# One ScalarE copy of two PSUM banks in the doubling levels of a chunked RWKV-7 recurrence

### What does this kernel compute?

```python
def step(s, inp):
    r_t, w_t, k_t, v_t, kk_t, a_t = inp
    sa = jnp.einsum('bhvk,bhk->bhv', s, -kk_t)
    s = (s * w_t[:, :, None, :]
         + sa[..., None] * (kk_t * a_t)[:, :, None, :]
         + v_t[..., None] * k_t[:, :, None, :])
    return s, jnp.einsum('bhvk,bhk->bhv', s, r_t)
...
s_final, o = lax.scan(step, s0, xs)          # 12 heads, 2048 prompt tokens, head size 64
```

### What was edited?

In levels 0 to 4, for groups 0 and 2, ScalarE waits for the transposed product and then takes both banks of the pair in one instruction of 128 x 1024, into one tile `both16` whose two halves are `t16` and `tt16`. The copy counts on `tc` alone, so the waits for `ttc` of these levels become waits for `tc`. Level 5, group 1 and the order of TensorE's and VectorE's instructions stay as they are.

```diff
-        t16, tt16, x16 = (m.sb(x, [P, H, P], F16) for x in ("t16", "tt16", "x16"))
+        both16, x16 = m.sb("both16", [P, 2, H, P], F16), m.sb("x16", [P, H, P], F16)
+        t16, tt16 = both16[:, 0], both16[:, 1]
...
         def ttc_wait(eng, t, l, g):
 
-            if g in ACT_TTC:
-                eng.wait_ge(S["ttc"], done((t * NL + l) * len(ACT_TTC) + ACT_TTC.index(g)))
+            if g in ACT_TTC and joins(l):
+                eng.wait_ge(S["ttc"], done(t * len(ACT_TTC) + ACT_TTC.index(g)))
+            elif g in ACT_TTC:
+                eng.wait_ge(S["tc"], done(lix(t, l, g)))
             else:
                 eng.wait_ge(S["ttd"], done((t * NL + l) * len(DVE_TTC) + DVE_TTC.index(g)))
...
+        both_banks = lambda t, l, g, n: pair(t, l, g)[0:n].rearrange("p s (h t) -> p s h t", h=4)[:, :, :, 0:n]
...
                     for l in levels(n):
                         for g in range(3):
+                            if g in ACT_TTC and not joins(l):
+                                act.wait_ge(S["tpt"], done(lix(t, l, g)))
+                                act.activation(both16[0:n, :, 4 * g:4 * g + 4, 0:n], both_banks(t, l, g, n), ACT.Copy).then_inc(S["tc"], 1)
+                                continue
                             act.wait_ge(S["tp"], done(lix(t, l, g)))
                             src, dst = product(t, l, g, n)
                             act.activation(dst, src, ACT.Copy).then_inc(S["tc"], 1)
```

### What does the profiler show before the change?

The page is one execution under the profiler, slowest core; times in us unless marked ns, Lnnn a source line. Parts: engine busy times, 40 slices in busy tenths (PEclk is TensorE's granted clock), DMA queues, the critical chain, the costliest instruction groups (busy, mean ns, idle before and its releaser), DMA issues. The chain is left out here.

```text
span 1663.4 us, 31567 instructions; the slowest of 8 cores (1652.5 to 1663.4 us)
## 1 busy us (share of the span) xinstructions
PE 1415.1 (85%) x12863; PEld 1291.8 (78%) x12863; DVE 1026.9 (62%) x2021; ACT 672.0 (40%) x1267; POOL 404.4 (24%) x314
## 2 busy tenths in 40 slices
PE   6989999999468888888888888888968646899996
PEld 5989999999457777777777777776757426799996
DVE  5655555794367777776767777777653215667742
ACT  4110101233055556655555566653432103544441
POOL 2100000364133332333333323333432220100001
PEclk9989999999779999999999999999977557899998
DMA  5521222274400000000000000011001118446650
GB/s 166 179 76 48 86 67 71 78 187 130 114 22 22 22 22 22 20 4 22 22 22 22 22 22 13 11 33 36 7 1 28 31 40 289 127 154 180 203 187 27
DMA packets 87918, 117.89 MB, mean 71 GB/s; under 512 B 15392, under 2 KB 71200, under 8 KB 87648
## 3 DMA queue, kind: packets, MB, share of 16 engines
q1 hardware_dynamic: 87776, 115.88, 23.5%
HBM read 95.09 MB, written 20.77 MB: 70 GB/s over the span
## 5 line engine op out<-in xcount | busy, mean ns | idle before, releaser
L63 PE MATMUL a_pp<-a_xh,a_wh 128*128 128x384 f32 (+2 forms) x824 | 264.3, 321 | 16.8 <-DVE a_wl L182 12.6
L64 PE MATMUL a_pp<-a_xl,a_wh 128*128 128x384 f32 (+2 forms) x824 | 262.7, 319 | 0.0
L65 PE MATMUL a_pp<-a_xh,a_wl 128*128 128x384 f32 (+2 forms) x824 | 262.4, 318 | 0.0
L955 DVE TENSOR_TENSOR b_x<-b_pB,b_lvl 128x512 f16<-128x512 f32 (+1 forms) x246 | 157.6, 674 | 72.1 <-PE b_pB L1287 70.6
L63 PEld LDWEIGHTS a_pp<-a_xh,a_wh 128*128 128x128 f32 x824 | 159.6, 194 | 17.9 <-issue 12.6
L64 PEld LDWEIGHTS a_pp<-a_xl,a_wh 128*128 128x128 f32 x824 | 159.4, 193 | 0.0
L65 PEld LDWEIGHTS a_pp<-a_xh,a_wl 128*128 128x128 f32 x824 | 159.3, 193 | 0.0
L1549 DVE TENSOR_TENSOR c_wl<-c_wraw,c_wh 128x1024 fp32r<-128x1024 f32 (+1 forms) x76 | 99.5, 1309 | 62.3 <-ACT c_wh L1506 60.3
L1287 PE MATMUL b_pB<-b_t,b_ph 128*128 128x128 f16 (+1 forms) x984 | 92.3, 219 | 46.9 <-DVE b_x L955 25.5
L1506 ACT ACTIVATE c_wh<-c_wraw 128x1024 fp32r<-128x1024 f32 (+1 forms) x76 | 85.7, 1128 | 106.0 <-PE c_pb L65 34.8
L1287 PEld LDWEIGHTS b_pB<-b_t,b_ph 128*128 128x128 f16 (+1 forms) x984 | 59.4, 97 | 75.6 <-DVE b_x L955 39.1
(11 more groups left out here) (268 smaller groups left out, 3992.6 us busy)
## 6 DMA issues: line engine op xcount, KB each, us to landing
c_wraw<-in_w_ffn_in SPq DMA_DIRECT2D x44, 512.0 KB, 3.6
a_wraw<-in_w_in SPq DMA_DIRECT2D x38, 512.0 KB, 5.3
b_fm<-s_fm SPq DMA_DIRECT2D x14, 832.0 KB, 5.6
c_wraw<-in_w_ffn_out SPq DMA_DIRECT2D x16, 704.0 KB, 4.3
s_fm<-a_out SPq DMA_DIRECT2D x52, 192.0 KB, 1.9
a_xraw<-in_xT SPq DMA_DIRECT2D x16, 384.0 KB, 7.6
s_fm<-a_out SPq DMA_DIRECT2D x33, 128.0 KB, 1.9
c_wraw<-in_w_branch SPq DMA_DIRECT2D x8, 512.0 KB, 12.5
```

Of the source, the lines that this page charges most:

```text
L63: pe.matmul(out, lhs[0], rhs[0], start=first, stop=False)
L64: pe.matmul(out, lhs[0], rhs[1], start=False, stop=False)
L65: return pe.matmul(out, lhs[1], rhs[0], start=False, stop=last)
L955: dve.tensor_tensor(x16[0:n, hs, 0:n], bank(pB, g % 2, n), lb, ALU.mult).then_inc(S["xm"], 1)
```

### What were the times without the change?

| what | value |
|---|---|
| time, median of three | 1667.8 us |
| profiled execution | 1665.24 us, span 1663.4 us |
| TensorE busy (matmul) | 1415.1 us, 85% |
| VectorE busy | 1026.9 us, 62% |
| ScalarE busy | 672.0 us, 40% |
| GpSimd busy | 404.4 us, 24% |
| granted TensorE clock, eight cores | 0.925 to 0.933 |
| 500 to 700 us, in the recurrence | TensorE 174.1 us busy, VectorE 145.5, ScalarE 119.4, granted clock 1.00 |

### Faster or slower?

New time over old: 1.0663, so slower.

The changed kernel takes 1778.55 us (median of 4 runs, 1776.35 to 1780.93) against 1668.51 us for the kernel before in the same runs: ratio 1.0663, 95% interval 1.063 to 1.0697, 110 us slower. The direction and the way the loop changes came as forecast, but the time lies outside the range (1710 to 1778) and well above the likeliest value of 1740.

A forecast was written before the change was run, and what follows sets the result against it. No engine is full in levels 0 to 4; a loop through ScalarE's copies and TensorE's ordered products binds, 2.85 us a level. Losing 4.5 us in each of sixteen chunks adds 72 us, giving 1740 us, range 1710 to 1778.

The forecast's parts named there:

- One instruction fewer saves only some 0.07 us a pair: ScalarE, levels 0 to 4: one 1024-column copy takes about 1.02 us against 1.08 for the two copies before.
- The start is later and the product is free later: Wide copy: starts 0.23 us after the product; the product is free 1.02 instead of 0.60 us after the start.
- New loop 4.06 us, or +1.2 a level: Steady level, from group 0's copy to the next level's: both wide copies in series, 4.06 us against 2.85.
- 0.1 to 0.2 us in level 0, 1.2 in levels 1 and 2, about 1.0 each in levels 3 and 4, so 4.5 us a chunk and +72 us: Loss by level: VectorE's state work holds level 0's end anyway; 4.5 us a chunk, +72 us over sixteen chunks.
- nothing behind level 5 absorbs the delay: After the doubling levels of a chunk: nothing found that takes up the 4.5 us lost in levels 0 to 4.
- The upper end allows for a lower clock: TensorE: more idle inside the levels could lower the granted clock and add time, allowed for only up to 1778 us.
- The strongest way to the other side: ScalarE's issue alone binds, later start hidden: two savings of 0.07 us in 80 levels, about 1657 us; faster, chance 0.03.

### Why the direction was right and the size wrong

**Main cause.** The kernel went from 1668.5 to 1778.6 us because the wide copy waits for the transposed product and gives both halves free only when all of it is done; with group 2's products ordered behind group 0's copy on TensorE and written into the same banks, two such copies and two turns of TensorE now stand in series in each doubling level. (Whether the order of TensorE or the shared banks hold group 2 back was not separated; the same copy ends both waits.) That takes a steady level from 2.85 to 4.07 us and a chunk of tokens from 47.0 to 51.9 us. A kernel that has the change and, besides, matmuls of zeros in TensorE's idle times takes 1745.6 us (ratio 1.0461, 1.0415 to 1.0507): that is the loop's own price, 79 us. The other 33 us are TensorE's granted clock, which falls to half for some 13 us in many chunks, because TensorE now idles more in the levels; with the idle filled, they are gone. Of the 39 us between the forecast of 1740 and the measured time, 33 are this clock and some 6 the loop.

**"One instruction fewer saves only some 0.07 us a pair": right.** The prediction took 1.02 us for 1024 columns, by a straight line through copies of 512 and 768, against 1.08 us for two overlapped copies (so its own numbers give 0.06). The wide copy measured 1.02 us; the two copies kept with the late signal made the level 4.19 instead of 4.07 us, 0.06 us a pair. ScalarE's busy time fell by 1.5 us in the whole kernel, with 164 instructions less. The Trainium skill, page "ScalarE: Activation LUTs", section "What ACT_TABLE_LOAD costs", says that an ACTIVATE with immediate scale and bias takes 186 ns plus 0.833 ns a column and that neighbours overlap by about 93 ns; by that a copy of 1024 columns takes an estimated 1.04 us. This trace agrees within 0.02 us (1.02, and starts 0.49 us apart for copies of 0.60).

**"The start is later and the product is free later": right, and the second is the larger.** With the kernel before made to wait for the transposed product and nothing else, a steady level took 3.22 us and the kernel 1690.9 us (ratio 1.0132, 1.0079 to 1.0185). So 0.37 of the 1.22 us per level are the late start. With the same late start and two copies, but one signal after both, the level took 4.19 us: the single signal is 0.97 us. The wide instruction then gives back 0.12 us (4.07).

**"New loop 4.06 us, or +1.2 a level": right.** It measured 4.07. The loop had been added up through both copies from the old timeline, and the pieces held: TensorE starts 0.15 us after the copy's end, the next products follow at 0.22 and 0.23 us, the next wide copy starts 0.42 us after the transposed product.

**"0.1 to 0.2 us in level 0, 1.2 in levels 1 and 2, about 1.0 each in levels 3 and 4, so 4.5 us a chunk and +72 us": nearly right.** The levels lost 0.24, 1.22, 1.21, 1.17 and 0.98 us, a chunk 4.9 us. Level 3 was furthest off (about 1.0 for 1.17): the sums for the next chunk that TensorE does in it do not hide the delay. They stand behind a product that waits for the wide copy (882.64 us in the trace after, the sums from 882.87), and so they move with it. The error is some 6 us over 16 chunks. That nothing behind level 5 absorbs the delay was right too.

**"The upper end allows for a lower clock": this is the step that failed.** The prediction named the clock and priced it at nothing in the likeliest case, though its own new loop said how much TensorE would idle: the same matmuls in a level of 4.07 instead of 2.85 us. The trace of the kernel before had the price of one stretch. One of its chunks had about 6.4 us at half clock and took 50.3 instead of 47.0 us, and its first chunk, where TensorE was busy 29.7 of 44.5 us, ran at 0.81. How often such stretches would come, those rows did not tell. But the kernel before already had matmuls of zeros in level 5 and at the end of each chunk, a hint that the clock could fall there. Measured with the change: TensorE busy 1.02 to 1.29 of 2 us in most slices of the levels (1.75 to 1.81 in levels 1 to 3 before), then a granted clock of 0.50, that is 1.2 instead of 2.4 GHz, for some 13 us from the end of level 4 on, 5.5 us a time, in five of the slowest core's 13 chunks between the first and the last two, and a shorter stretch in a sixth. The page "TensorE: Matmul & The Clock Gate" of the Trainium skill says in "Part 1: The HAM clock gate" that the gate has two levels, half or all of the pulses, and that how busy TensorE has been decides between them. The slices of 0.50 and 1.00 agree, and a chunk's 0.88 is a mixture of the two.

That it is the idle and not another effect of the change is shown by filling it: chunks of 57.4 us at 0.88 become chunks of 52.0 at 1.00 with the same copies and the same order of the other work, and with one wait of TensorE placed a little earlier. It is shown a second time with two copies and the late signal, where the kernel goes from 1851.95 to 1759.44 us by the fillers alone. What is not settled is which of the levels' idle times lets the clock fall; the fillers went into both kinds together. The length of the level alone does not say it: with the wide copy for group 0 only, and for group 2 only, a steady level takes 3.42 and 3.41 us, but eight of the slowest core's 13 chunks ran at 0.97 with the first and one at 0.93 with the second.

**The strongest way to the other side**, that ScalarE's issue alone binds and the kernel ends at 1657 us, fell with the idle times: ScalarE waits 0.52 and 1.01 us for TensorE before its wide copies in each level.

### What carries over to other kernels?

Before two small instructions on a dependent path are joined into one, write down when each of their results is needed and by whom: the joined one starts with the last of the inputs and frees all outputs at its end, and here that cost 1.2 us a level against 0.12 us of saved issue. Sum the new loop through all engines from single rows of the old timeline; that came within 0.01 us for a steady level. Then compare TensorE's busy share in the new, longer loop with stretches of the old trace in which the clock fell, and put the price of such a stretch into the likeliest case, not only into the upper end. Matmuls of zeros already standing in a kernel are a hint to do so.

### What did the runs show that was not expected?

How sharply the clock turns a small delay into a large one. Between the wide copy and two copies with the same waits and the same single signal lie 0.12 us a level, about 0.5 us a chunk (51.9 and 52.4 us at full clock); yet the kernels take 1778.55 and 1851.95 us, because on the slowest core the low stretch comes in about every second chunk with the one, and in every chunk with the other. The clock fell although no idle time of TensorE in the levels before was longer than 0.98 us. With the idle filled the two differ by 14 us (1745.6 and 1759.44).

Matmuls of zeros in idle time cost almost nothing here: six of 512 columns in levels 1 to 4, three in levels 0 and 5, left the chunk at 52.0 us against 51.9 without them. They put 30 more matmuls into each chunk and made the kernel 33 us faster with the wide copies, and 92 us with two copies and one signal.
